# A gate table in DRAM, stored in runs of 32 KB and loaded in runs of 512 bytes

### What does this kernel compute?

```python
def peer(x, w_q, sub_keys, u_tab, v_tab):
    ...
    sc, idx = lax.top_k(s, PEER_TOPK)
    ...
    gates = jax.nn.softmax(top_sc, axis=-1)
    def block(args):
        xb, eb, gb = args
        act = jax.nn.gelu(jnp.einsum('ted,td->te', u_tab[eb], xb), approximate=False)
        return jnp.einsum('te,ted->td', gb * act, v_tab[eb])
    ...
```

### What was edited?

The DRAM tensor is laid out as [token block, row, expert of the row, token] where it was [token block, pair of experts, row, expert of the pair and token]. Its size is the same, 24 MB. In a store, each partition (a row) now writes one run of 128 x 64 numbers, 32 KB, where it wrote 64 runs of 512 bytes, 64 KB apart. In a load, each partition takes from each of the six blocks one run of 512 bytes, as before; the 128 runs of one block lie 32 KB apart, where they lay one behind the other (64 KB in one piece). What lands in SBUF is the same.

```diff
-            g_view = gates_dram.rearrange("(b r i) c -> b i r c", b=G_STORES, i=N_KEYS)
+            g_view = gates_dram.rearrange("(b i) c -> b i c", b=G_STORES)
             for b in range(G_STORES):
                 sp.wait_ge(g_out, (b + 1) * STORE_GROUPS)
-                sp.dma_start(g_view[b, :, :, :], g_build[b % 2][:, :, :].rearrange("p (r j) t -> p r (j t)", j=2)).then_inc(g_stored[b % 2], 16)
+                sp.dma_start(g_view[b, :, :], flat[b % 2]).then_inc(g_stored[b % 2], 16)
             for r in range(2):
                 sp.wait_ge(g_stored[r], 16 * G_STORES // 2)
...
-            g_pairs = gates_dram.rearrange("(b r) c -> r b c", b=G_STORES)
+            g_pairs = gates_dram.rearrange("(b i) (r c) -> r i b c", b=G_STORES, c=2 * G_COLS)
...
-                    sp.dma_start(g_pair(e), g_pairs[bass.ds((j - 1) * (P // 2), P), :, :]).then_inc(e_in[(e - 1) % STREAMS], 16)
+                    sp.dma_start(g_pair(e), g_pairs[j // 2, :, :, :]).then_inc(e_in[(e - 1) % STREAMS], 16)
...
-    gates_dram = nc.dram_tensor("gates_by_expert", (N_DENSE // G_COLS * (N_KEYS // 2) * N_KEYS, 2 * G_COLS), F32, kind="Internal").ap()
+    gates_dram = nc.dram_tensor("gates_by_expert", (N_DENSE // G_COLS * N_KEYS, N_KEYS * G_COLS), F32, kind="Internal").ap()
```

### What does the profiler show before the change?

How to read it: one execution, slowest core, us unless ns; L and a number is a source line. 1 busy time by engine, 2 the same in 40 slices (tenths; PEclk the granted TensorE clock), 3 DMA queues, 4 the chain that set the end, 5 groups by cost and what they waited for, 6 DMA issues and landing times. The chain is left out here.

```text
span 3699.2 us, 38176 instructions
## 1 busy us (share of the span) xinstructions
PE 3309.6 (89%) x12661; PEld 2090.0 (56%) x12661; DVE 2533.3 (68%) x5332; ACT 813.1 (22%) x1821; POOL 1541.9 (42%) x1296
## 2 busy tenths in 40 slices
PE   8999897959988579999999677799999999999995
PEld 6878564546657445556555466455555555555552
DVE  6231785551125598799987589587888888888767
ACT  2122673421111112222222477000000000000000
POOL 0000000000000278777777335356666666665664
PEclk9799997979999789999999777899999999999997
DMA  3011200021121689999999679999999999999995
GB/s 119 23 60 71 76 1 0 1 80 52 35 86 62 248 311 350 354 339 356 351 344 357 224 268 325 363 389 385 401 397 392 394 396 401 389 401 391 401 397 215
DMA packets 390517, 943.84 MB, mean 255 GB/s; under 512 B 30932, under 2 KB 173524, under 8 KB 390360
## 3 DMA queue, kind: packets, MB, share of 16 engines
q0 software_dynamic: 184320, 671.17, 47.7%
q1 hardware_dynamic: 206040, 270.74, 21.1%
HBM read 899.59 MB, written 42.21 MB: 255 GB/s over the span
## 5 line engine op out<-in xcount | busy, mean ns | idle before, releaser
L725 PE MATMUL experts_h_ps<-mix_mix_t,experts_g_build 128*128 128x384 f32 x2048 | 684.4, 488 | 21.0 <-DMA experts_g_build<-gates_by_expert 21.0
L733 PE MATMUL experts_y_ps<-experts_g_build,experts_weighed_e 128*128 128x512 f32 x1536 | 680.2, 593 | 0.1
L243 POOL DMA_INDIRECT route_u_rows<-in_u,route_expert x256 | 306.8, 1198 | 787.9 <-DVE route_expert L134 686.0
L662 POOL DMA_INDIRECT experts_u_rows<-in_u,experts_expert_now x384 | 464.1, 1209 | 359.4 <-DVE experts_dots L876 237.8
L662 POOL DMA_INDIRECT experts_v_rows<-in_v,experts_expert_now x384 | 451.7, 1176 | 323.6 <-DVE experts_acc L885 218.0
L725 PEld LDWEIGHTS experts_h_ps<-mix_mix_t,experts_g_build 128*128 128x128 f32 x2048 | 391.4, 191 | 320.4 <-issue 62.9
L885 DVE SCALAR_TENSOR_TENSOR experts_acc<-experts_v_rows,experts_weight,experts_acc 128x1024 f32<-128x1024 f32 x384 | 493.1, 1284 | 90.2 <-DMA experts_v_rows<-in_v,experts_expert_now 67.2
L876 DVE CUSTOM_DVE_ANT_0 experts_u_rows<-experts_u_rows,experts_x_mid 128x1024 f32<-128x1024 f32 x384 | 461.6, 1223 | 129.7 <-DMA experts_u_rows<-in_u,experts_expert_now 127.2
L733 PEld LDWEIGHTS experts_y_ps<-experts_g_build,experts_weighed_e 128*128 128x128 f32 x1536 | 292.5, 190 | 340.0 <-issue 305.5
L298 PE MATMUL route_y_ps<-route_v_rows,route_diag 128*128 128x512 f32 x1024 | 456.6, 598 | 27.2 <-DMA route_v_rows<-in_v,route_expert 21.3
L298 PEld LDWEIGHTS route_y_ps<-route_v_rows,route_diag 128*128 128x128 f32 x1024 | 190.1, 191 | 262.2 <-issue 255.8
(11 more groups left out here) (305 smaller groups left out, 4364.2 us busy)
## 6 DMA issues: line engine op xcount, KB each, us to landing
experts_g_build<-in_u_t SPq DMA_DIRECT2D x128, 512.0 KB, 7.3
experts_g_build<-in_v SPq DMA_DIRECT2D x128, 512.0 KB, 9.8
gates_by_expert<-experts_g_build SPq DMA_DIRECT2D x6, 4096.0 KB, 31.6
experts_g_build<-gates_by_expert SPq DMA_DIRECT2D x64, 384.0 KB, 8.1
proj_w_raw<-in_w_in SPq DMA_DIRECT2D x6, 2048.0 KB, 8.0
merge_w_raw<-in_w_in SPq DMA_DIRECT2D x16, 512.0 KB, 5.7
route_w_q<-in_w_q SPq DMA_DIRECT2D x8, 1024.0 KB, 12.3
experts_u_rows<-in_u,experts_expert_now POOLq DMA_INDIRECT x384, 8.1
```

Of the source, the lines that this page charges most:

```text
L243: nc.gpsimd.indirect_dma_start(rows[:, :], None, table, bass.IndirectOffsetOnAxis(ap=routes["expert"][:, t, at:at + 1], axis=0)).then_inc( ...
L662: nc.gpsimd.indirect_dma_start(rows[q % RING][:, :], None, table, bass.IndirectOffsetOnAxis(ap=expert_now[m][:, s:s + 1], axis=0)).then_in ...
L725: last = nc.tensor.matmul(h_ps[e % 2][:, 0:N_DENSE], u_e(e, k), x1t[:, k, DENSE_START:SEQ], start=(k == 0), stop=(k == KT - 1))
L733: last = nc.tensor.matmul(y_ps[t][c][:, :], weighed_e[e % 2][:, t * P:(t + 1) * P], v_e(e, c), start=False, stop=final)
```

### How fast was the old version?

| What | Value |
|---|---|
| Median of 3 runs | 3703.81 us (3700.64 to 3705.27) |
| Profiled execution, its own time | 3701.01 us |
| Its span in the profile | 3699.2 us |
| Mean granted TensorE clock | 0.939 of full speed |
| TensorE matmuls busy | 3309.6 us (89%) |
| VectorE busy | 2533.3 us (68%) |
| GpSimd busy | 1541.9 us (42%) |
| ScalarE busy | 813.1 us (22%) |
| DMA | 390,517 packets, 943.84 MB, mean 255 GB/s |

### What happened to the run time?

Change in run time: +0.24%.

The changed kernel takes 3712.3 us (median of 13 runs, 3707.94 to 3717.68), the kernel before 3702.29 us in the same comparison (13 runs, 3697.73 to 3710.97). The ratio is 1.0024, 95% interval [1.0017, 1.0031]: slower by about 9 us (3702.29 x 0.0024 is 8.9; the two medians lie 10.0 us apart).

What follows compares the result with a forecast made beforehand. TensorE was taken as the bound: idle for the last store, then busy without a gap. Store 7 us less, first load 1 us more, so 3704 - 6 = 3698; one more microsecond spared gives 3697 us, range 3685 to 3716.

Steps and rivals of the forecast that it cites:

- The other five stores: Gate-table stores before the last one: run beside VectorE's work, which seldom waits there, so off the path; no gain counted.
- The last store: Last 4 MB gate-table store, TensorE idle for it: 12 us instead of 19.11 with long runs, 7 us less.
- 1.5 us of start and completion: Part of the last 4 MB store's forecast time, an estimate added to 10.6 us of data, giving 12 us.
- 219 GB/s: Starting rate of the last 4 MB store: 4,194,304 bytes in 19.11 us, in runs of 512 bytes.
- the microsecond that was allowed for: First load of gates after the last store: 1 us more, as its lines in DRAM now lie apart.
- the one microsecond that a shorter idle time was expected to spare: TensorE's first 32 matmuls: less idle time may spare 1 us of the some 3 us they lost.
- The strongest way to the other side: Dense part: scattered reads lengthen VectorE's waits beyond its 27.2 us slack, giving 3725 us; slower by over 0.2%: chance 0.23.
- the end would move with the start of the dense part: Dense part: VectorE's products wait for TensorE's, so starting about 6 us earlier ends the kernel at 3698 us.

### Why was the prediction wrong?

**The main cause.** Forecast were 3697 us, 7 us less than before. The change makes the kernel slower by about 9 us instead, because the stores of the gate table with 32 KB runs take the DMA engines from the gathers of `u` and `v` rows that run beside them. The next gathered row lands in 15 to 16 us, where the slowest took 8.6 us before. VectorE frees a gathered row every 2.3 us and there are six of them, so that it can go on for about 12 us after a late gather was issued (15.6 us to landing, of which it waited 3.6); the rest it waits, 3.4 us on average for each of the second to the fifth store, 13.6 us in all. No gather is issued beside the first store, and it costs nothing. At the end 4.5 us come back between the last store and TensorE's dense part. 13.6 - 4.5 = 9.1 us, and the ratio 1.0024 on 3702 us is 8.9 us. With the same layout and the same loads but stores in runs of 512 bytes, the kernel took 3704.3 us, 1.0004 times the kernel before [0.9993, 1.0015]; with short runs for the first five stores and a long one for the last, VectorE had no wait beside the first five, the last gave its gain, and the ratio was 0.9993 [0.9982, 1.0005].

**The step that failed.** The prediction set the first five stores aside as off the path: "The other five stores run beside VectorE's work, which seldom waits there". That VectorE did not wait there was true, and the conclusion was false. The path ran through VectorE in that stage, and its gathers came in time because the slowest landed in 8.6 us, within the 12 us that six rows last; beside the store's 512-byte packets they had 242 GB/s. The rate alone does not decide it: beside stores with 4 KB runs the gathers had 172 GB/s for 19.7 us, less than the 225 GB/s that VectorE uses, and it still did not wait, as the slowest landed in 11.4 us. The prediction asked whether the five stores were waited for, not what a faster store would do to the transfers beside it. The DMA engines were already full there: 372 GB/s during the second store.

The Trainium skill, page "DMA: Bandwidth & Descriptors", section "Queues, rings and completion order", says that each DMA engine takes turns between its queues and switches only at the end of a packet. The runs agree in kind: beside the store's packets of 0.5, 4 and 32 KB the gathers, always in 4 KB packets, had 242, 172 and 118 GB/s. They do not fit turns of one packet each in size, if a packet of the profile is a packet in that sense: by that the gathers would have, as an estimate, an eighth of the store's bytes beside 32 KB, and they had 1.82 MB to its 4.19. How an engine chooses is not seen in these traces.

**The last store.** The mechanism was right and its size too large. Forecast were 12 us for it, from 10.6 us of data at 395 GB/s and 1.5 us of start and completion, which no run shows by itself; it took 13.6 us instead of 19.1, a gain of 5.5 us and not 7. Both the forecast and its starting point, 219 GB/s with 512-byte runs, took this store to have the engines alone. It does not: within its 19.1 us 1.57 MB of gathered rows moved too, and within the 13.6 us of the long one 0.89 MB, 5.10 MB in all at 375 GB/s. The first store, beside which no gather is issued, took 16.1 us before and 12.1 us after: the 12 us were right for a store that has the engines to itself, with a gain of 4.0 us and not 7. The first load of gates after the last store took 6.4 us where it had taken 5.5, the microsecond that was allowed for. But that was not for the layout: with the same layout and loads, and stores with runs of 512 bytes, of 4 KB, or a long last one alone, it took 5.5 us each time. Where the microsecond comes from stays open. TensorE's first 32 products took 12.60 us instead of 13.55, the one microsecond that a shorter idle time was expected to spare. Its granted clock over the first 5 us was 0.59 of full speed after 16.5 us without products and 0.50 after 21 us. The products begin 4.5 us sooner after the last store's issue, not 6.

**The dense part.** The strongest way to the other side was named there: loads of gates from places 32 KB apart would take the full DMA engines longer in the dense part, for 3725 us, a figure given without working. It did not happen. Those loads land in 8.1 us by median in both kernels, and TensorE's sections keep their rhythm to 0.01 us over 1273 us. VectorE's waits for rows of `u` grew by 8.2 us and its slack shrank by 4.5 us, and TensorE first waited for VectorE at its last section, 0.4 us. That the end would move with the start of the dense part held: 1366.4 us from one to the other before, 1365.7 us after. So the kernel came out slower, but not by the route that was feared. The Trainium skill, page "DMA: Bandwidth & Descriptors", section "Latency and other measured facts", reports DRAM copies that lose rate with row pitches of 2 MiB and more; for the pitch of 32 KB here no loss is seen.

**What is not settled.** The profiled span grew by 11.5 us, more than the 9.1 us of the two effects. Part is a later start of the last stage: its first gather is issued 5.5 us later, after stages that the change does not touch, and over the profiles of five kernels (before, changed, and the three other store forms) that moment lies anywhere between 2074.9 and 2085.8 us. It is taken for scatter, since single profiles cannot say more. Against it stands the stretch from the first store to the second, 32.3 us where the kernel before had 35.0; with the three other store forms it was 32.4 to 33.4 us, so that the 35.0 is the odd one and may be scatter as well. Taken over the whole building of the table, from the clearing of VectorE's accumulator to the last store's issue, the changed kernel took 244.8 us and the kernel before 233.6: 11.2 - 4.5 = 6.7 us, and the interval of the ratio, 6.3 to 11.5 us, holds this as it holds 9.1. Whether it is the packet's length alone, or also that the 4 KB stores are two DMAs, was not tried with a 32 KB store in two DMAs; with 512 bytes, one DMA or two made no difference (149.1 and 149.9 us from second to sixth store). Whether runs of 4 KB, or a long last store alone, bring a real gain also stays open: their stretches say 3 to 5 us, and the intervals of their times hold both that and nothing.

### What carries over to other kernels?

A transfer that nobody waits for still has a cost if its engines are shared: before making it quicker, look up which other queue is served in the same stretch, how long its ring of buffers lasts (12 us here), and how near to that its transfers already land. Here long runs helped at the last store, which TensorE waits for, and cost time beside gathers that VectorE waits for; runs as long as the gathers' own packets (4 KB) gave a store that had the engines alone the same speed (12.0 us against 12.1) and made nobody wait, though a gain in the whole time is not shown. In reading the profile, "VectorE does not wait here" is a reading of the present balance of the queues, and a change to one of them has to be checked against the landing times that the other is left with.

### What did the runs show of the hardware?

With the DMA engines to itself, a store of 4 MB from SBUF to DRAM took 16.1 us with runs of 512 bytes, 12.0 us with 4 KB (two DMAs) and 12.1 us with 32 KB: all of the gain is there at 4 KB. The last store, with 0.9 to 1.6 MB of gathers beside it, took 19.1, 15.5 and 13.6 us (14.2 where only the last was long). A run of 32 KB stayed one packet in the record: the change took 48,384 packets away (390,517 to 342,133), as 49,152 runs of 512 bytes became 768 of 32 KB. With 4 KB against 4 KB packets the gathers had 45% of the bytes (3.39 of 7.58 MB; with 32 KB packets beside them 30%, 1.82 of 6.01 MB), though at most six gathered rows of each kind are under way at a time.
